# Second attention of an encoder layer: which engine multiplies the maps, scales the queries and makes the low halves

## What was changed

The negation moves into the maximum and the scale into the copies that write the queries, for both attentions. In the second attention ScalarE multiplies the maps, VectorE makes the low parts of each head's inputs, and GpSimd has no arithmetic left in the heads but the power, which now stands behind its loop over the first attention. VectorE's order in a head changes as well.

```diff
     for n in range(2 * QK_W // 512):
-        g.append(dict(..., kind="rope_da", dst="qkT", row=512 * n, n=512))
+        g.append(dict(..., kind="rope_da", dst="qkT", row=512 * n, n=512,
+                      scale=DA_SCALE if 512 * n < QK_W else 1.0))
...
@@ pool_attention
-            def one_mla(h, p, first):
-                if isinstance(h, int) and h == 1:
-
-                    pool.wait_ge(ms_out, 1)
-                    nc.gpsimd.tensor_tensor(msr[:], msr[:], half[:], ALU.pow).then_inc(rms_ready, 1)
-                kd, n = next_qk(h, ml)
-                if kd:
-                    pool_qk(pool, ml, n, 1 - p)
-                pool_v(pool, ml, h, p)
-
             for h in range(HEADS):
                 one_da(h, h % 2, h == 0)
             store_gate(2 * HEADS - 1)
-            heads_loop(pool, one_mla)
+            pool.wait_ge(ms_out, 1)
+            nc.gpsimd.tensor_tensor(msr[:], msr[:], half[:], ALU.pow).then_inc(rms_ready, 1)
...
+        def act_scale(act, h, u, first):
+
+            for j in range(2):
+                T = 4 * h + 2 * u + j
+                act.wait_ge(ml.inverse, T + 1)
+                if not first or u >= 1:
+                    act.wait_ge(ml.turned, T - 1)
+                else:
+                    act.wait_ge(da.turned, NT * HEADS)
+                nc.scalar.activation(amap[:, j, :], probs[:, u % 2, j, :], ACT.Copy,
+                                     scale=soft[:, u % 2, 6 + j:7 + j]).then_inc(ml.mapped, 1)
...
@@ act_attention, one_mla
                     act_map(act, ml, h - 1, 2, is1(h))
                     act_map(act, ml, h - 1, 3, is1(h))
                     act_exp(act, ml, h, 0, first)
+                    act_scale(act, h, 0, first)
                 act_next(ml, h, p)
                 act_map(act, ml, h, 0, first)
                 act_map(act, ml, h, 1, first)
                 act_exp(act, ml, h, 1, first)
+                act_scale(act, h, 1, first)
                 act_v(act, ml, h, p)
...
@@ dve_top
-            nc.vector.tensor_reduce(s[:, 0:2], ps[:, 2 * (u % 2):2 * (u % 2) + 2, :], AX_X, ALU.max).then_inc(kd.topped, 1)
-            dve.wait_ge(kd.topped, U + 1)
-            nc.vector.tensor_scalar(s[:, 2:4], s[:, 0:2], -kd.scale, None, ALU.mult).then_inc(kd.biased, 1)
+            nc.vector.tensor_reduce(s[:, 2:4], ps[:, 2 * (u % 2):2 * (u % 2) + 2, :], AX_X, ALU.max,
+                                    negate=True).then_inc(kd.biased, 1)
...
@@ dve_combine, second attention
-                dve.wait_ge(kd.exped, 2 * (U + 1))
-                nc.vector.reciprocal(s[:, 6:8], s[:, 4:6]).then_inc(kd.inverse, 1)
-                dve.wait_ge(kd.inverse, U + 1)
                 for j in range(2):
-                    T = 2 * U + j
-                    if not first or u >= 1:
-                        dve.wait_ge(kd.turned, T - 1)
-                    elif kd is ml:
-                        dve.wait_ge(da.turned, NT * HEADS)
-                    nc.vector.tensor_scalar(amap[:, j, :], pr[:, j, :], s[:, 6 + j:7 + j], None,
-                                            ALU.mult).then_inc(kd.mapped, 1)
+                    dve.wait_ge(kd.exped, 2 * U + j + 1)
+                    nc.vector.reciprocal(s[:, 6 + j:7 + j], s[:, 4 + j:5 + j]).then_inc(kd.inverse, 1)
...
@@ dve_attention, one_mla
                 else:
-                    dve_combine(dve, ml, h - 1, 1, False)
                     if is1(h):
...
                     else:
                         dve_take(dve, h - 2)
                         dve_norm(dve, h - 2)
+                        dve_repeat(dve, h - 1, False)
                     dve_top(dve, ml, h, 0)
                     dve_map(dve, ml, h - 1, 2)
                     dve_map(dve, ml, h - 1, 3)
                 dve_combine(dve, ml, h, 0, first)
                 dve_top(dve, ml, h, 1)
                 dve_map(dve, ml, h, 0)
                 dve_map(dve, ml, h, 1)
-                if not first:
-                    dve_repeat(dve, h - 1, is1(h))
+                nk, n = next_qk(h, ml)
+                if nk:
+                    dve_qk(dve, n, 1 - p)
+                dve_combine(dve, ml, h, 1, first)
+                dve_v(dve, h, p)
+                if is1(h):
+                    dve_repeat(dve, 0, True)
```

More of the change, by code:

```diff
@@ L43 @@
 TOPK = 4
+DA_SCALE = DA_DIM ** -0.5
+MLA_SCALE = (NOPE + ROPE) ** -0.5
 EPS = 1e-6
@@ L80, in groups_of_projection @@
     for n in range(2 * QK_W // 512):
-        g.append(dict(w="w_in", col=512 * n, kt=KD, src="h", kind="rope_da", dst="qkT", row=512 * n, n=512))
+        g.append(dict(w="w_in", col=512 * n, kt=KD, src="h", kind="rope_da", dst="qkT", row=512 * n, n=512,
+                      scale=DA_SCALE if 512 * n < QK_W else 1.0))
     for n in range(QK_W // 512):
@@ L84, in groups_of_projection @@
     for n in range(2):
-        g.append(dict(w="uq_nope", col=4 * n, kt=Q_LORA // P, src="q", kind="cols", dst="qnT", row=512 * n, n=512))
-    g.append(dict(w="uq_rope", col=0, kt=Q_LORA // P, src="q", kind="rope_mla", dst="qrT", row=0, n=512))
+        g.append(dict(w="uq_nope", col=4 * n, kt=Q_LORA // P, src="q", kind="cols", dst="qnT", row=512 * n, n=512,
+                      scale=MLA_SCALE))
+    g.append(dict(w="uq_rope", col=0, kt=Q_LORA // P, src="q", kind="rope_mla", dst="qrT", row=0, n=512, scale=MLA_SCALE))
     for n in range(2):
@@ L567, in hybrid_encoder_layer, with attention_kind @@
         v_seen = sem("v_seen")
-        def attention_kind(name, units, score_tiles, scale, loads, dmas):
+        def attention_kind(name, units, score_tiles, loads, dmas):
             k = Kind()
-            k.name, k.units, k.scale, k.loads, k.dmas = name, units, scale, loads, dmas
+            k.name, k.units, k.loads, k.dmas = name, units, loads, dmas
             k.items = NT // units
@@ L584, in attention_kind @@
             k.scored = sem(f"{name}_scored")
-            k.topped = sem(f"{name}_topped")
             k.biased = sem(f"{name}_biased")
@@ L595, in attention_kind @@
             return k
-        da = attention_kind("da", 4, 2, DA_DIM ** -0.5, 2, 2)
-        ml = attention_kind("mla", 2, 2, (NOPE + ROPE) ** -0.5, 3, 4)
+        da = attention_kind("da", 4, 2, 2, 2)
+        ml = attention_kind("mla", 2, 2, 3, 4)
         termed = sem("termed")
@@ L944, in act_exp @@
                 nc.scalar.activation(probs[:, u % 2, j, :], ps[:, 2 * (u % 2) + j, :], ACT.Exp,
-                                     bias=soft[:, u % 2, 2 + j:3 + j], scale=kd.scale,
+                                     bias=soft[:, u % 2, 2 + j:3 + j],
                                      accum_out=soft[:, u % 2, 4 + j:5 + j]).then_inc(kd.exped, 1)
+        def act_scale(act, h, u, first):
[8 more added lines that the diff above has]
+                                     scale=soft[:, u % 2, 6 + j:7 + j]).then_inc(ml.mapped, 1)
         def act_map(act, kd, h, t, first):
@@ L1112, in dve_take, with dve_qk, dve_v @@
                                     ALU.subtract).then_inc(ml.taken, 1)
+        def dve_qk(dve, h, p):
+            for n, (r, (hi, lo)) in enumerate(zip(raws(ml, h), parts(ml, h, p))):
+                dve.wait_ge(ml.hi, ml.loads * h + n + 1)
+                nc.vector.tensor_tensor(lo[:], r[:], hi[:].bitcast(F32), ALU.subtract).then_inc(ml.lo, 1)
+        def dve_v(dve, h, p):
+            dve.wait_ge(ml.v_hi, h + 1)
+            hi, lo = v_part(ml, h, p)
+            nc.vector.tensor_tensor(lo[:], v_rows(ml, h)[:], hi[:].bitcast(F32), ALU.subtract).then_inc(ml.v_lo, 1)
         def dve_repeat(dve, h, first):
@@ L1190, in dve_attention @@
             heads_loop(dve, one_mla)
-            dve_combine(dve, ml, last, 1, False)
             dve_take(dve, last - 1)
@@ L2251, in finish @@
                     wait_stage(act, j)
-                    link(nc.scalar.activation(ostage[store_no[j] % 2][:], bank_set(s), ACT.Copy))
+                    link(nc.scalar.activation(ostage[store_no[j] % 2][:], bank_set(s), ACT.Copy, scale=g.get("scale", 1.0)))
                     nc.scalar.sem_inc(stage_full, 1)
@@ L2260, in finish_turn @@
                 wait_stage(act, j)
-                link(nc.scalar.activation(ostage[store_no[j] % 2][:], bank_set(set_of(j)), ACT.Copy))
+                link(nc.scalar.activation(ostage[store_no[j] % 2][:], bank_set(set_of(j)), ACT.Copy, scale=PG[j]["scale"]))
                 nc.scalar.sem_inc(stage_full, 1)
```

## What the kernel has to compute

```python
    def one_block(qs):
        qn, qr = qs
        sc = (jnp.einsum('bqhd,bkhd->bhqk', qn, k_nope)
              + jnp.einsum('bqhr,bkr->bhqk', qr, k_r))
        p = jax.nn.softmax(sc.astype(jnp.float32) * scale, axis=-1).astype(v.dtype)
        return jnp.einsum('bhqk,bkhe->bqhe', p, v)
```

## The kernel as it stood

| | before |
| --- | --- |
| median of 3 runs | 1942.69 us |
| profiled execution, its own time | 1939.44 us |
| its span | 1937.7 us |
| TensorE (PE) busy | 1843.3 us, 95% |
| VectorE (DVE) busy | 1459.2 us, 75% |
| ScalarE (ACT) busy | 1189.7 us, 61% |
| GpSimd (POOL) busy | 264.4 us, 14% |
| granted TensorE clock, mean | 0.979 |
| second attention, first to last matmul with the shared keys' low part | 497.4 to 603.5 us |

### Its profile

How to read it: one execution, slowest core, us unless ns; L and a number is a source line. 1 busy time by engine, 2 the same in 40 slices (tenths; PEclk the granted TensorE clock), 3 DMA queues, 4 the chain that set the end, 5 groups by cost and what they waited for, 6 DMA issues and landing times.

```text
span 1937.7 us, 25667 instructions
## 1 busy us (share of the span) xinstructions
PE 1843.3 (95%) x8887; PEld 1521.4 (79%) x8887; DVE 1459.2 (75%) x1143; ACT 1189.7 (61%) x1044; POOL 264.4 (14%) x266
## 2 busy tenths in 40 slices
PE   5999999999788998899999999999999999999995
PEld 4888887777677887688888888888888888888884
DVE  4242231876688444999999999999999999999995
ACT  4433333877555122577877777777777777777763
POOL 0000001222432000521111111001110111101100
PEclk9999999999899997899999999999999999999998
DMA  5333445433123442899999999999999999999993
GB/s 184 109 109 119 143 142 198 129 111 132 57 85 136 146 161 115 283 390 396 388 392 389 385 392 384 387 382 381 390 382 381 382 375 390 383 380 386 377 379 112
DMA packets 188568, 530.21 MB, mean 274 GB/s; under 512 B 21938, under 2 KB 54229, under 8 KB 188519
## 3 DMA queue, kind: packets, MB, share of 16 engines
q1 hardware_dynamic: 172848, 485.09, 66.3%
q0 software_dynamic: 14928, 44.42, 8.1%
q10 hardware_dynamic: 742, 0.04, 0.0%
HBM read 495.84 MB, written 42.11 MB: 278 GB/s over the span
## 4 chain that ended last, share of the span: by engine, by line
PE 88%; DVE 4%; issue 3%; DMA 2%; POOL 1%; ACT 1%; ACTq 0%; SPq 0%; POOLq 0%; DVEq 0%
PE ps L2064 35%; PE ps L2067 17%; PE ps L544 4%; PE ps L545 4%; PE ps L546 4%; PE ps L551 2%; PE ps L552 2%; PE ps L553 2%; PE ps L868 2%; PE ps L2042 2%; PE ps L869 1%; PE ps L870 1%; PE ps L2050 1%; PE ps L777 1%; PE ps L805 1%
## 5 line engine op out<-in xcount | busy, mean ns | idle before, releaser
L1733 DVE TENSOR_TENSOR wlo<-raw,whi 128x2048 fp32r<-128x2048 f32 x128 | 292.9, 2290 | 23.2 <-ACT whi L1566 22.2
L1733 DVE TENSOR_TENSOR mwlo<-mraw,mwhi 128x2048 fp32r<-128x2048 f32 x128 | 290.3, 2288 | 19.4 <-ACT mwhi L1566 17.9
L1733 DVE TENSOR_TENSOR mwlo<-raw,mwhi 128x2048 fp32r<-128x2048 f32 x128 | 287.3, 2286 | 2.4
L1566 ACT ACTIVATE mwhi<-mraw 128x2048 fp32r<-128x2048 f32 x128 | 242.5, 1913 | 57.1 <-DMA mraw<-in_w_down 23.1
L1566 ACT ACTIVATE whi<-raw 128x2048 fp32r<-128x2048 f32 x128 | 245.4, 1918 | 46.4 <-DMA raw<-in_w_down 19.0
L466 DVE TENSOR_TENSOR wlo<-raw,whi 128x2048 fp32r<-128x2048 f32 (+2 forms) x46 | 100.6, 2188 | 205.8 <-ACT whi L460 205.3
L1566 ACT ACTIVATE mwhi<-raw 128x2048 fp32r<-128x2048 f32 x128 | 242.0, 1914 | 12.7 <-PE ps L2067 8.8
L2064 PE MATMUL ps<-mwhi,xT_hi 128*128 128x512 f32 x760 | 238.7, 395 | 0.6 <-DVE mwlo L1733 0.6
L2064 PE MATMUL ps<-mwlo,xT_hi 128*128 128x512 f32 x760 | 235.0, 391 | 0.0
L2067 PE MATMUL ps<-mwhi,xT_lo 128*128 128x512 f32 x760 | 234.9, 390 | 0.0
L460 ACT ACTIVATE whi<-raw 128x2048 fp32r<-128x2048 f32 (+2 forms) x46 | 84.3, 1834 | 178.4 <-PE ps L546 108.7
(11 more groups left out here) (349 smaller groups left out, 3753.0 us busy)
## 6 DMA issues: line engine op xcount, KB each, us to landing
raw<-in_w_up SPq DMA_DIRECT2D x126, 1024.0 KB, 9.2
raw<-in_w_gate SPq DMA_DIRECT2D x66, 1024.0 KB, 10.1
mraw<-in_w_down SPq DMA_DIRECT2D x64, 1024.0 KB, 8.7
raw<-in_w_down SPq DMA_DIRECT2D x64, 1024.0 KB, 10.6
mraw<-in_w_gate SPq DMA_DIRECT2D x62, 1024.0 KB, 10.6
raw<-in_w_in SPq DMA_DIRECT2D x24, 1024.0 KB, 5.4
raw<-in_w_uq SPq DMA_DIRECT2D x18, 256.0 KB, 4.6
qkT_scratch<-ostage POOLq DMA_DIRECT2D x4, 1024.0 KB, 8.1
```

The costliest lines, as they stand in the source:

```text
L1566: nc.scalar.activation(mwhi[slot_of(g, c, MSPL)][:], mraw[slot_of(g, c, MRAW)][:], ACT.Copy).then_inc(m_hi_done, 1)
L1733: nc.vector.tensor_tensor(mwlo[s][:], mraw[r][:], mwhi[s][:].bitcast(F32), ALU.subtract).then_inc(m_lo_done, 1)
```

## Measured

Run time went up by 0.58%.

| | before | after |
| --- | --- | --- |
| median (6 runs each) | 1942.16 us | 1953.23 us |
| range | 1934.92 to 1943.59 | 1949.15 to 1955.69 |
| profiled execution, its span | 1937.7 us | 1950.0 us |
| VectorE busy | 1459.2 us | 1434.8 us |
| ScalarE busy | 1189.7 us | 1207.6 us |

The kernel became slower: ratio 1.0058, 95% interval 1.0044 to 1.0072, about 11 us. VectorE has less work than before.

A forecast was written before the change was run, and what follows sets the result against it. No engine was taken as full; a head of the second attention was a ring of short waits. Heads +2 to -2 us, ends 3 us back less 1: about -2 from 1942.7, so 1940.5 us, range 1932 to 1947.

The forecast's parts named there:

- no measurable change as the likeliest case: Whole kernel: a time within 0.2% of the one before, chance 0.45, against 0.36 for faster and 0.19 for slower.
- 2 lost to 2 won in the heads: Second attention: the change per head, taken seven times, gives +2 to -2 us.
- The ring of a head: Second attention: 7.8 us from high halves through value half, then 6.3 us to the next queries, 14.1 us a head.
- 0.3 lost to 0.2 won a head: Second attention: a new head of 14.1 or 13.6 us set against 13.87 us before.
- The better case of 13.6 us: Second attention: a head takes 13.6 us instead of 14.1 if the hops overlap better.
- a sum of -2 us: Whole kernel: heads, entry and last head's tail together give about -2 us from 1942.7 us.
- TensorE no longer waits for the repeat: End of a head: the repeat moves ahead of the maximum, ending TensorE's 13.9 us in seven waits.
- 3 us back at the entry and in the last head's tail, less 1: Second attention's two ends: 3 us won, less 1 us for the products ahead of ScalarE's take.
- The way to the other side: Every head: reciprocals queued behind low halves delay products and value load by 1 us; about 1949 us; slower had chance 0.19.

## Review

### Why the prediction was wrong

The forecast was 1940.5 us (1932 to 1947) with no measurable change as the likeliest case; the kernel took 1953.23 us against 1942.16, ratio 1.0058 (1.0044 to 1.0072).

**The main cause.** In each head of the second attention ScalarE's second pair of map products waits 1.40 us for reciprocals that VectorE makes only behind three low halves; ScalarE's value copy (the high part of the values) stands behind the products, VectorE's value half (their low part) behind that copy (1.86 us of waiting), and the loads of the next values and queries behind that half. Exchanging only the value copy and the products on ScalarE took the kernel from 1950.7 to 1943.2 us (ratios to the kernel before 1.0040 and 1.0006, intervals apart), and heads 1 to 6 in the traces from 86.8 to 81.6 us. So 5 to 7.5 us of the 11 are this. It needed both halves of the change: with the products put back on VectorE the kernel took 1939.6 us, with the low halves put back on GpSimd 1943.7 us. These three runs, and the 1950.7 us they are held against, had the second cause below removed. The scaled queries, the negated maximum and the earlier repeats of the later heads stayed in all of them, so they are not the loss; what each of them gains was not measured alone.

**The second cause.** The repeat is VectorE's copy that spreads the inverse roots of a head's norm for TensorE. In head 1, the second of the eight, the first repeat was put last in VectorE's order, behind low halves, reciprocals and value half. TensorE idled 5.41 us there, and head 1 took 18.5 us against 13.6. Moved up, the head took 13.7 us, but the next heads gave part back to their loads; some 3 us remained in heads 1 to 6 of the trace. In the medians, 1950.7 against 1953.2 and 1951.4 us, that gain is not clear of the noise.

In the traces the second attention lost 0.8 us in the first head, 4.8 in head 1, 5.3 in heads 2 to 6 and 1.1 in the last, and began 0.8 us sooner: 11.2 us. The forecast had 2 lost to 2 won in the heads and 2 won at both ends.

Point by point:

- *The ring of a head, from the high halves of its inputs to the value half and on through the load of the next queries, would take 14.1 us.* This was right: heads 2 to 6 took 71.1 us, 14.2 each. The terms were nearly right too: 8.0 us from the high halves to the value half against 7.8 (its terms add up to 7.9; two products took 1.3 us and not 1.1), and 6.1 to 6.9 us from there to the next head's high halves (heads 2 to 5), against 6.3.
- *Against 13.87 us before, so 0.3 lost to 0.2 won a head.* This is the step that failed first. 13.87 us was one head. Heads 1 to 6 of the kernel before took 79.5 us, 13.2 each, as two of them took only 12: from the high halves to the value half they took 6.9 us on average, so the change added 1.0 us there. The same ring set against that mean gives 0.9 us a head, about 6 us in seven heads. (The two ends are also exchanged: 14.1 and 13.6 against 13.87 are 0.2 lost and 0.3 won.)
- *The better case of 13.6 us, and so a sum of -2 us.* The overlap that it counted on could not come, as the waits stood in one chain through both engines' orders. It came when the value copy went ahead of the products: heads of 13.6 us. Even that is 0.4 us a head more than the 13.2 before; what holds the rest was not tested. VectorE waited 1.4 us a head there for ScalarE's output copy, which is still behind the products.
- *TensorE no longer waits for the repeat (13.9 us in seven waits).* It waits for it once, for 5.4 us, and 13.2 us in five waits for the low halves in its place. The prediction spoke of the repeat moved ahead of the maximum and did not see that the first one moved the other way: it put that wait at nothing, and head 1 lost 4.8 us.
- *3 us back at the entry and in the last head's tail, less 1.* This was wrong in sign: the first head took 21.4 us against 20.6, and the last, to its last low half, 16.1 against 15.0. The two products that had stood 4.67 us in the chain went, but TensorE then waited 6.9 us there for ScalarE's squares (3.5 before), which now stand behind two products as well. With the products back on VectorE that wait was 3.6 us and the first head took 18.1 us, so the gain that was expected at the entry was there to be had.
- *The way to the other side: reciprocals behind the low halves hold up the products and the value load by 1 us a head, 1949 us.* This is what happened, 1.0 us a head. But it is not a loss beside the ring: the ring of 14.1 us already had the reciprocals behind the low halves and the value copy behind the products. The mechanism was named and priced almost rightly, and given too small a chance.

VectorE did gain what was meant. A map product on VectorE took 907 ns on average in the kernel before, and 484 ns in the kernel with the products on VectorE and no low halves on GpSimd. The kernel before shows both: five of its sixteen pairs had no low half of GpSimd beside them and took 0.88 us each, the other eleven had one or more and took 1.57 to 4.66 us. By the Trainium skill, SBUF — State Buffer, section "Who interferes with whom", the two engines share a pair of ports that the first to issue holds for its whole instruction, and a product of this kind on VectorE may want that pair; these times agree with it. The low halves took VectorE 0.6 us each, GpSimd 1.3 us.

### What to carry to other kernels

Moving work between engines that run in order moves everything behind it too: for each instruction that goes into another queue, ask what it waits for, and what stands behind it that needs neither the instruction nor what it waits for. Put the copy that frees a load buffer ahead of the work that waits for another engine, and look at special cases of a loop (here head 1) on their own. When a ring's new length is set against the old one, take the mean of all rounds and not one round, as rounds of a pipelined loop may differ by 2 us in 13.

### What the runs showed of the hardware

In the kernel before, two map products on VectorE took 0.88 us alone and 1.92 us when a low half of GpSimd started beside them:

```profile
536.83 0.88 DVE L1097 TENSOR_SCALAR amap<-probs,soft 128x512 f32<-128x512 f32 x2
...
542.38 1.92 DVE L1097 TENSOR_SCALAR amap<-probs,soft 128x512 f32<-128x512 f32 x2
...
542.65 1.36 POOL L728 TENSOR_TENSOR vlo<-v_raw,vhi 128x512 fp32r<-128x512 f32 x1 [0.96 <-ACT vhi L708]
```

A negation of two columns took VectorE 0.17 us, but 1.24 us when a GpSimd low half had just started (566.45 and 566.37 in the kernel before). Of the 16 in the stage, the five that stood beside a low half took 1.01 to 1.25 us and the other eleven 0.17 us. One of these eleven ran inside GpSimd's power (516.18 to 521.63 us) and was not held up, so not every instruction of GpSimd does this. So work on GpSimd can cost VectorE's shortest instruction a microsecond, most of the 1.3 us that such a half takes. That agrees with what the Trainium skill, SBUF — State Buffer, section "Who interferes with whom", states: the port pair is held for the whole instruction.

A kernel whose waits are regular need not be the fastest: with the value copy first every head took 13.5 to 13.8 us, 81.6 us in sum, while the kernel before, with heads between 11.9 and 14.3 us, took 79.5 us for the same six. In it two heads ran at a granted clock of 1.00 and 0.96 (533 to 545 and 573 to 585 us) and took 12 us; the changed kernel's heads had 0.77 to 0.94, and the one at 0.94 (581 to 595 us) still took 14.1 us. So a high clock alone did not make a head short. Whether the clock made the two heads of the kernel before short or the shorter pauses kept the clock up was not separated.
